# Moving down-weight loads from SyncE's queue to ScalarE's, and a wait of SyncE ahead of gate-up load 7

## The diff under test

SyncE waits for all overflow sends before it asks for gate-up weights 7, and then asks only for gate-up weights. The down weights of experts 6 to 15 are asked for by ScalarE, in the queue in which it loads the tiles' rows, each when the tile that last used its buffer has left TensorE's down product.

```diff
-            def next_dn(n):
-                sp.wait_ge(s_dn, 2 * (LAST_USE[held_before(dn_buffer, n)] + 1))
-                load_dn(n, n)
-
-            for n in range(7, 11):
+            sp.wait_ge(s_over, 16 * TOP * T)
+            for n in range(RING_GU, E):
                 next_gu(n)
-            for n in range(6, 10):
-                next_dn(n)
-            next_gu(11)
-            next_gu(12)
-            next_dn(10)
-            next_dn(11)
-            next_gu(13)
-            next_gu(14)
-            next_dn(12)
-            next_dn(13)
-            next_gu(15)
-            next_dn(14)
-            next_dn(15)
...
+            def next_dn(g):
+
+                for n in range(RING_DN, E):
+                    if LAST_USE[held_before(dn_buffer, n)] == g:
+                        act.wait_ge(s_dn, 2 * (g + 1))
+                        act.dma_start(w_dn[dn_buffer(n)], w_dn_d[n:n + 1].rearrange("o q p f -> p (o q) f"))\
+                            .then_inc(s_wdn[dn_buffer(n)], 16)
...
             load_x(6)
+            next_dn(1)
             for g in range(3, LAST + 1):
...
                 if g + 4 <= LAST:
                     load_x(g + 4)
+                if g < LAST:
+                    next_dn(g - 1)
             left_y(LAST)
```

## The program it belongs to

```python
def hier_moe(h, w_rg, b_rg, w_re, b_re, w_gate, w_up, w_down):
    ...
    wts = pg_top * pe_top / jnp.sum(pe_top, axis=-1, keepdims=True)
    eid = g_idx * EXPERTS_PER_GROUP + e_idx
    combine = jnp.sum(jax.nn.one_hot(eid, N_EXPERTS, dtype=jnp.float32) * wts[..., None], axis=-2)
    a = jnp.einsum('bsd,edf->bsef', h, w_gate)
    u = jnp.einsum('bsd,edf->bsef', h, w_up)
    hid = jax.nn.silu(a) * u * combine[..., None].astype(h.dtype)
    return jnp.einsum('bsef,efd->bsd', hid, w_down)
# x = x + hier_moe(RMSNorm(x)); D_MODEL 1024, D_EXPERT 256, all float32
```

## Where the time went without the edit

| what | before |
|---|---|
| median of 3 runs | 467.6 us (466.69 to 469.45) |
| the profiled execution | 468.72 us, span 466.9 us |
| PE busy | 437.2 us (94%) |
| DVE, ACT, POOL busy | 213.0, 141.3, 150.0 us |
| chain that ended last | PE 82%, DVE 5%, DMA 4%, issue 3% |
| `in_w_gu` loads | 16 of 2048 KB, 19.4 us to landing |
| `in_w_dn` loads | 16 of 1024 KB, 15.9 us to landing |
| `slot_rows` loads by ACT | 8 of 514 KB, 8.0 us to landing |

### One profiled run, no edit

How to read it: one execution, slowest core, us unless ns; L and a number is a source line. 1 busy time by engine, 2 the same in 40 slices (tenths; PEclk the granted TensorE clock), 3 DMA queues, 4 the chain that set the end, 5 groups by cost and what they waited for, 6 DMA issues and landing times.

```text
span 466.9 us, 7366 instructions
## 1 busy us (share of the span) xinstructions
PE 437.2 (94%) x2658; PEld 210.6 (45%) x2658; DVE 213.0 (46%) x672; ACT 141.3 (30%) x329; POOL 150.0 (32%) x161
## 2 busy tenths in 40 slices
PE   4999999998999999999999998998995999999982
PEld 2554544453555555555455655672332333333220
DVE  2222755514566564564546576766922222222110
ACT  1231431123565556563435253441000000000000
POOL 1151488878279990000001020221431011111121
PEclk9999999999999999999999999988997999999997
DMA  8999993005200000069601044698999999999642
GB/s 317 383 429 355 404 405 145 0 0 214 85 1 0 2 0 1 2 251 410 240 0 45 3 140 176 227 373 305 341 328 384 414 384 367 368 399 360 206 70 38
DMA packets 27882, 100.09 MB, mean 214 GB/s; under 512 B 3393, under 2 KB 4929, under 8 KB 27457
## 3 DMA queue, kind: packets, MB, share of 16 engines
q1 hardware_dynamic: 22224, 86.74, 48.1%
q0 software_dynamic: 3888, 8.41, 7.6%
q10 hardware_dynamic: 1728, 4.40, 2.5%
HBM read 75.35 MB, written 29.97 MB: 226 GB/s over the span
## 4 chain that ended last, share of the span: by engine, by line
PE 82%; DVE 5%; DMA 4%; issue 3%; ACT 2%; POOL 1%; POOLq 0%; DVEq 0%; ACTq 0%
PE bank L1538 22%; PE bank L1920 14%; PE bank L1736 10%; PE bank L1522 7%; PE bank L1948 7%; PE bank L1653 6%; PE bank L1573 4%; PE bank L1608 3%; PE bank L1617 2%; DMA slot_rows<-arena,small 2%; PE bank L1899 2%; DMA arena<-slot_rows 2%; PE bank L1678 2%; PE bank L1764 2%; PE bank L1746 1%
## 5 line engine op out<-in xcount | busy, mean ns | idle before, releaser
L1538 PE MATMUL bank<-arena 128*128 128x512 f32 (+1 forms) x256 | 112.4, 584 | 6.0 <-DVE arena L1044 6.0
L1920 PE MATMUL bank<-arena 128*32 (+1 forms) x704 | 82.5, 621 | 0.0
L1538 PEld LDWEIGHTS bank<-arena 128*128 128x128 f32 x256 | 47.5, 195 | 49.9 <-issue 49.5
L1522 PEld LDWEIGHTS bank<-small,arena 128*128 128x128 f32 x328 | 37.6, 141 | 39.6 <-issue 33.1
L1736 PE MATMUL bank<-arena 128*128 128x512 f32 x112 | 54.1, 605 | 0.6 <-issue 0.6
L1119 DVE COPY arena<-bank 128x512 f32<-128x512 f32 (+2 forms) x64 | 36.1, 587 | 33.6 <-PE bank L1522 33.5
L720 POOL DMA_INDIRECT out<-arena x11 | 17.0, 1548 | 102.7 <-issue 59.2
L1522 PE MATMUL bank<-small,arena 128*128 128x128 f32 x328 | 48.5, 277 | 0.7 <-DVE arena L1036 0.4
L1920 PEld LDWEIGHTS bank<-arena 128*32 128x32 f32 x704 | 22.2, 114 | 50.4 <-issue 50.3
L590 POOL TENSOR_SCALAR small<-small 128x1 f32<-128x1 f32 x16 | 3.6, 223 | 124.7 <-DVE small L1166 73.4
L1948 PE MATMUL bank<-arena 128*32 128x512 f32 (+1 forms) x352 | 39.8, 593 | 1.0 <-DVE arena L1457 1.0
(11 more groups left out here) (213 smaller groups left out, 505.5 us busy)
## 6 DMA issues: line engine op xcount, KB each, us to landing
arena<-in_w_gu SPq DMA_DIRECT2D x16, 2048.0 KB, 19.4
arena<-in_w_dn SPq DMA_DIRECT2D x16, 1024.0 KB, 15.9
slot_rows<-arena SPq DMA_DIRECT2D x1, 13364.0 KB, 51.6
arena<-slot_rows ACTq DMA_DIRECT2D x8, 514.0 KB, 8.0
arena<-in_w_out SPq DMA_DIRECT2D x2, 2048.0 KB, 7.7
arena<-in_x_turned SPq DMA_DIRECT2D x4, 512.0 KB, 7.3
arena<-in_x SPq DMA_DIRECT2D x4, 512.0 KB, 12.9
arena<-in_w_in_k SPq DMA_DIRECT2D x1, 2048.0 KB, 14.4
```

Of the source, the lines that this page charges most:

```text
L1522: last = nc.tensor.transpose(TPB[p % 2][0:s.shape[-1], b * P:(b + 1) * P], s, ident)
L1538: last = nc.tensor.matmul(product_bank(i)[:, 0:width], hT[:, t, k, :], w[:, k, :], start=(k == 0), stop=(k == KD - 1))
L1920: last = nc.tensor.matmul(GU[g % 2][BLK * b:BLK * (b + 1), :], xT[g % 2][:, k, BLK * b:BLK * (b + 1)], w, start=(k == 0), stop=(k == KD - 1))
```

## Timing with the edit

The edit cost 1.7% of the run time.

The changed kernel takes 476.06 us (median of 4 runs, 473.30 to 478.93), against 467.91 us before: a ratio of 1.0169 (95% interval 1.0141 to 1.0198), so it is slower by 1.7%. A run more than 1.5% above the fastest of its kernel is left out of every ratio here. The profiled execution took 473.30 us with a span of 471.5 us, 4.6 us more than the span before.

The account below looks back on a forecast made before the run. From 340 us on TensorE was taken as the bound, with one hole. Removing 5.00 + 2.96 = 8.0 us gave about 459.6 us; about 1 us left for late weights or remaining hole made 460.5 us, range 457.5 to 466.

Parts of the forecast that it names:

- SyncE's wait for the overflow sends closes the hole: Ahead of tile 4's transposes: the row load ends before TensorE reaches it at 351.8 us, removing the 5.00 us stop.
- 3 to 5: Overflow sends, with gate-up 7 and 8 held back until they land: expected to land some 3 to 5 us sooner.
- up to five gate-up loads: SyncE's queue from 328 us on: up to five 2 MB loads share the DMA engines with sends and row load.
- the hole and its slow clock: TensorE at tile 4's rows: 5.00 us stop plus 2.96 us slower work behind it, 8.0 us, all on the path.
- about 1 us for late weights: Allowance of about 1 us for late weights or a remaining part of the hole, giving 460.5 us.
- the DMA engines are busy until about 438 us: Counted against the gain: DMA engines busy until about 438 us, with gate-up 7 starting some 3 us later.
- deadlines come 8 us earlier: Gate-up weights from gate-up 7 on: needed 8 us earlier, counted against the gain.
- SyncE can ask for gate-up 13 earlier: SyncE no longer waits for down products; gate-up 13, asked for at 395.75 us, had its buffer free some 4 us earlier or more.
- The slack of the rows behind down weights in ScalarE's queue: ScalarE's queue: down weights ahead of rows have more than 10 us of slack.
- The way to the slower side: Sends slow by themselves land at 348.8 us, weights start 8 us later, late tiles wait: 470 us; slower, chance 0.06.

## Afterwards

### Why the prediction was wrong

The prediction was 460.5 us, between 457.5 and 466; the changed kernel took 476.06 us, a ratio of 1.0169 (1.0141 to 1.0198).

The main cause of the outcome: from about 345 to 420 us the DMA engines are as full as TensorE, and in every profile with whole down loads tile 8 of the mixture of experts starts within 1 us of the landing of gate-up 13, the last of the weights that it needs. Before, that load landed at 418.4 us, 1 us before TensorE got there. The hole, TensorE's stop of 5.00 us for the rows of tile 4, was slack against that. With SyncE's wait alone the hole was closed, gate-up 13 landed at 418.2 us all the same, and the kernel took 469.61 us, ratio 1.0035 (1.0007 to 1.0062). With the same wait and half of each down load of experts 6 to 15 left out, the weights were in time, and it took 462.36 us, ratio 0.9892 (0.985 to 0.9935). So with fewer bytes the same wait left no weights late. In every profile with whole loads the rest of the span, from the start of tile 8's gate-up, is nearly the same: 47.6 us before, where no wait stood ahead of it, and 48.9 to 49.8 us in the five other profiles, where one did and the clock was lower behind it.

The loss comes from the second part of the change. In a queue of their own, the down loads pass gate-up loads that were asked for earlier. The plainest sign is gate-up 10, which tile 6 needs. With SyncE's wait alone it was asked for at 346.92 us and took 31.0 us to land; with both parts it was asked for at 346.76 us and took 47.0. The views of the loads issued from 344 to 352 us, of which it is the second, show this, first with the wait alone, then with both parts:

```profile
DMA to landing us min/median/max: 25.1/28.1/31.0
...
DMA to landing us min/median/max: 35.1/41.1/47.0
```

The wait was the same in both, and so was the gap that it leaves in the DMA engines (113 and 108 GB/s from 340 to 345 us), so the difference is the move's. The move alone, with the hole still there, made the kernel slower by 0.6% (ratio 1.0061, 1.0026 to 1.0096) and put a wait of 4.05 us for gate-up weights ahead of tile 8. With both parts tile 8 started at 422.57 us, 4.1 us later than with the wait alone. The DMA view by queue, from 340 us to the start of tile 8, shows what came ahead of it (queue, kind: packets, MB, share of 16 engines; q1 is SyncE's, q10 ScalarE's, q0 GpSimd's). The wait alone, to 418.52 us:

```profile
DMA packets 7940, 29.17 MB, mean 371 GB/s; under 512 B 840, under 2 KB 840, under 8 KB 7934
q1 hardware_dynamic: 5873, 23.15, 73.6%
q0 software_dynamic: 1053, 2.24, 15.0%
q10 hardware_dynamic: 1008, 3.68, 11.6%
```

The whole change, to 422.57 us:

```profile
DMA packets 8333, 30.85 MB, mean 374 GB/s; under 512 B 826, under 2 KB 826, under 8 KB 8324
q1 hardware_dynamic: 4135, 16.45, 49.8%
q10 hardware_dynamic: 3173, 12.07, 36.0%
q0 software_dynamic: 1016, 2.21, 14.3%
```

The rate is nearly the same, and 1.68 MB more had been moved, nearly all of it by the two hardware queues together (28.52 MB against 26.83); at 374 GB/s that is 4.5 us, near the 4.1 us by which tile 8 is later. ScalarE's queue also holds 3.68 MB of rows in both; what is left of its 12.07 MB, 8.4 MB, is eight down loads, where SyncE's order put six ahead of gate-up 13. The Trainium skill, "DMA: Bandwidth & Descriptors", section "Issuing engines are not separate DMA queues", says that DMAs begun by different engines run on the same 16 DMA engines and interleave; the rates of 371 and 374 GB/s agree. Its section "Queues, rings and completion order" has each DMA engine go round between its queue rows, packet by packet; the 47.0 us of gate-up 10 against 31.0 agree with a queue that has to share.

Point by point:

- That SyncE's wait for the overflow sends closes the hole was right. The load of tile 4's rows was asked for at 341.52 us instead of 348.79 us, 7.3 us earlier where the prediction had 3 to 5. Of these 5.7 us are the sends, 2.6 us from GpSimd's last one to the load instead of 8.3; the other 1.6 us are not shown to be the wait's, as the last send itself began at 338.90 us instead of 340.46. In two other kernels with the wait 1.46 and 1.97 us of the hole stayed. The prediction saw up to five gate-up loads beside the sends; three had been asked for by then (at 328.06, 339.69 and 340.11 us), the other two at 348.40 and 348.81 us. Tile 3's gate-up started 8.1 us earlier, and took 7.00 us instead of 8.80.
- That the hole and its slow clock, 5.00 + 2.96 = 8.0 us, are all on the path to the end was wrong: closed alone they gave nothing (469.61 us). They were on the chain of waits of the execution before, but a second chain, the weights through the DMA engines, reached tile 8 only 1 us sooner than it.
- The term that was mis-sized is the one that was to cover this, "about 1 us for late weights". It measured 7.87 + 2.98 us of waits and 3.76 us of slower clock behind them, 14.6 us in the profiled execution. With SyncE's wait alone it was already 4.25 + 1.78 us of waits and 4.5 us of slower clock, 10.5 us. The prediction had said itself that the DMA engines are busy until about 438 us and that deadlines come 8 us earlier, and didn't work out what that costs.
- That SyncE can ask for gate-up 13 earlier was right (381.48 us instead of 395.75) and worth nothing: it landed 4.0 us later. With full DMA engines an earlier request brings no byte earlier if more bytes are let in ahead of it.
- The slack of the rows behind down weights in ScalarE's queue was judged, and rightly: no wait for rows came after 338 us. What the same down weights take from SyncE's queue was not judged at all.
- The way to the slower side that the prediction named, slow sends that start the weights 8 us later, with late gate-up weights at the late tiles and 470 us, had the right outcome for the wrong reason: the sends landed in 2.6 us.

What stays open: the two parts of the change cost 0.35% and 0.6% alone and 1.7% together. The sum of waits says that closing the hole makes deadlines earlier, so that the same late load costs more, but no run separates this from the 183 GB/s that the DMA engines moved less from 340 to 345 us during SyncE's wait. That is 0.9 MB, by an estimate 2.4 us at the 374 GB/s above, which could be part of why the wait alone gained nothing; with half-size down loads a like gap made no weight late. Nor is it shown what the closed hole is worth when weights are in time. The 462.36 us have both the wait and fewer bytes in them, and with the half-size loads and no wait four runs took 460.33, 461.63, 467.55 and 469.55 us; in the one that was profiled (461.63 us) the sends began 3.9 us earlier than in the kernel before, and the hole was only 1.45 us.

### What to carry to other kernels

Before a hole of one engine is closed, read how early the loads for the tiles behind it land: here one landed 1 us ahead of its use with the DMA share at 1.0 all the way, and a hole of 5.00 us on the chain of waits was worth nothing. A load that is put into a second queue no longer stands behind the loads of the first; here a gate-up load asked for at the same time took 16 us longer to land, so only what is needed soonest belongs there. What helped in this stage, which both engines fill, was fewer bytes; an earlier start of the stream was not tried.

### What the runs showed of the hardware

- The overflow sends, which took 8.30 us after GpSimd's last one had begun while gate-up loads shared the DMA engines, took 2.6 us when SyncE held its loads back (the last one at 338.90 us, the row loads that wait for them asked for at 341.52 us). In the other profiles they took 2.6 to 3.5 us with SyncE's wait and 7.7 and 8.5 us without.
- From 335 us on the profiles show seven stops of TensorE of 3.86 to 13.04 us, and each was followed by a lower granted clock: 0.58 in the stretch from 390 to 400 us behind the 7.87 us wait, where the full clock is 1.00; 64 gate-up matmuls took 9.27 us there instead of 7.07. Shorter stops went both ways. After stops of 1.78, 2.22 and 2.98 us 64 gate-up matmuls took 8.63 to 8.77 us. After stops of 1.45, 1.46, 1.97 and 2.35 us they took 7.07 us, and the granted clock of the stretch was 1.00.
